# VectorE makes the second rest of the weight sums in the FFN tiles of half size

**Profile.** How to read it: one execution, slowest core, us unless ns; L and a number is a source line. 1 busy time by engine, 2 the same in 40 slices (tenths; PEclk the granted TensorE clock), 3 DMA queues, 4 the chain that set the end, 5 groups by cost and what they waited for, 6 DMA issues and landing times.

```text
span 2494.3 us, 38049 instructions
## 1 busy us (share of the span) xinstructions
PE 2453.1 (98%) x15238; PEld 2108.9 (85%) x15238; DVE 1707.4 (68%) x2563; ACT 1252.8 (50%) x1801; POOL 1353.4 (54%) x672
## 2 busy tenths in 40 slices
PE   9999999999999999999999999999999999999999
PEld 7899987777789999877877889999877777999987
DVE  7777752978587777586766677776587566777764
ACT  6333343668453333567455554333555685333343
POOL 3777744222457777446544357776444124777754
PEclk9999999999999999999999999999999999999999
DMA  4333343111323333222101123333332113333333
GB/s 151 102 102 102 102 135 93 60 60 52 102 89 106 102 102 104 83 85 85 52 28 35 52 94 106 103 104 108 97 93 85 43 37 99 102 102 102 102 103 126
DMA packets 61807, 223.65 MB, mean 90 GB/s; under 512 B 6720, under 2 KB 6848, under 8 KB 61504
## 3 DMA queue, kind: packets, MB, share of 16 engines
q1 hardware_dynamic: 60944, 218.07, 27.2%
q10 hardware_dynamic: 688, 3.15, 0.3%
HBM read 219.10 MB, written 2.10 MB: 89 GB/s over the span
## 4 chain that ended last, share of the span: by engine, by line
PE 79%; DVE 11%; ACT 5%; issue 3%; DMA 1%; POOL 1%; SPq 0%; DVEq 0%; ACTq 0%; POOLq 0%
PE ps L748 6%; PE ps L749 6%; PE ps L750 6%; PE ps L622 5%; PE ps L623 5%; PE ps L624 5%; PE ps L614 4%; PE ps L613 4%; PE ps L612 4%; PE ps L1105 2%; PE ps L1107 2%; PE ps L1106 2%; PE ps L1906 1%; PE ps L1908 1%; PE ps L1907 1%
## 5 line engine op out<-in xcount | busy, mean ns | idle before, releaser
L3084 POOL TENSOR_TENSOR w_lo<-raw,w_hi 128x1024 fp32r<-128x1024 f32 (+1 forms) x403 | 932.7, 2324 | 949.3 <-ACT w_hi L497 934.2
L497 ACT ACTIVATE w_hi<-raw 128x1024 fp32r<-128x1024 f32 (+1 forms) x405 | 396.2, 982 | 637.0 <-PE ps L614 396.7
L3091 POOL TENSOR_TENSOR t_lo<-t_sum,t_hi 128x1024 fp32r<-128x1024 f32 x142 | 340.8, 2423 | 60.5 <-DVE t_sum L864 37.2
L748 PE MATMUL ps<-mid_hi,w_hi 128*128 128x512 f32 x704 | 274.8, 390 | 0.5 <-DVE mid_lo L924 0.5
L749 PE MATMUL ps<-mid_lo,w_hi 128*128 128x512 f32 x704 | 274.7, 390 | 0.0
L750 PE MATMUL ps<-mid_hi,w_lo 128*128 128x512 f32 x704 | 273.9, 389 | 0.0
L622 PE MATMUL ps<-sx_hi,t_hi 128*128 128x256 f32 x852 | 241.8, 284 | 6.1 <-DVEq L965 3.9
L623 PE MATMUL ps<-sx_lo,t_hi 128*128 128x256 f32 x852 | 241.1, 283 | 0.0
L624 PE MATMUL ps<-sx_hi,t_lo 128*128 128x256 f32 x852 | 241.1, 283 | 0.0
L988 DVE SCALAR_TENSOR_TENSOR h<-ps,h 128x512 f32<-128x512 f32 x320 | 200.4, 684 | 32.3 <-PE ps L750 22.6
L502 ACT ACTIVATE t_hi<-t_sum 128x1024 fp32r<-128x1024 f32 x142 | 149.2, 1059 | 104.7 <-DVE t_sum L862 66.3
(11 more groups left out here) (464 smaller groups left out, 6417.7 us busy)
## 6 DMA issues: line engine op xcount, KB each, us to landing
raw<-in_units_dram SPq DMA_DIRECT2D x406, 512.0 KB, 3.6
h<-in_x_t_dram SPq DMA_DIRECT2D x4, 512.0 KB, 7.3
toep<-in_rel_table_dram ACTq DMA_DIRECT2D x1, 2048.0 KB, 7.7
out_dram<-h SPq DMA_DIRECT2D x3, 512.0 KB, 5.8
p_f<-in_p_t_dram ACTq DMA_DIRECT2D x2, 512.0 KB, 3.6
const<-in_constants_dram SPq DMA_DIRECT2D x1, 832.0 KB, 5.9
out_dram<-h SPq DMA_DIRECT2D x2, 256.0 KB, 3.7
vec<-in_vectors_dram SPq DMA_DIRECT2D x1, 137.5 KB, 2.2
```

Source lines behind the costliest of these rows:

```text
L497: nc.scalar.activation(w_hi[:, n % W_SLOTS, begin:], raw[:, n % RAW_SLOTS, begin:], ACT.Copy).then_inc(s_whi, 1)
L748: nc.tensor.matmul(out, hi, mid_hi[:, mid, :], start=(k == 0), stop=False)
L3084: nc.gpsimd.tensor_tensor(w_lo[:, n % W_SLOTS, begin:], raw[:, n % RAW_SLOTS, begin:], w_hi[:, n % W_SLOTS, begin:].bitcast(F32), ALU.subt ...
L3091: nc.gpsimd.tensor_tensor(t_lo[x % 2][part][:, :, :], t_sum[x % 2][part][:, :, :], t_hi[x % 2][:, 2 * part:2 * part + 2, :].bitcast(F32), ...
```

**Old kernel.**

| | before |
|---|---|
| time, median of 3 runs | 2495.87 us (2495.43 to 2496.24) |
| profiled execution: its own time / its span | 2496.05 us / 2494.3 us |
| TensorE (PE) busy | 2453.1 us, 98% |
| TensorE weight loads (PEld) busy | 2108.9 us, 85% |
| VectorE (DVE) busy | 1707.4 us, 68% |
| GpSimd (POOL) busy | 1353.4 us, 54% |
| ScalarE (ACT) busy | 1252.8 us, 50% |
| the rests of weight sums on GpSimd (L3091) | 142 instructions, 340.8 us, mean 2423 ns |
| chain that ended last | PE 79%, DVE 11%, ACT 5%, issue 3%, DMA 1%, POOL 1% |

**Computes.**

```python
def swiglu(h, w_gate, w_up, w_down):
    return (jax.nn.silu(h @ w_gate) * (h @ w_up)) @ w_down   # 1024 x 2816, 2816 x 1024

x = x + 0.5 * swiglu(rms_norm(x, ffn1_norm), ...)
x = x + hybrid_mixer(...)
x = x + 0.5 * swiglu(rms_norm(x, ffn2_norm), ...)
...
for i in range(2):          # the second block
    h = h + mixer_i(rms_norm_2(h, ln_mix[i]))
    h = h + swiglu_2(rms_norm_2(h, ln_ffn[i]), ffn_w_in[i], ffn_w_out[i])
    h = h + (p[i] @ ple_w_proj[i]) * jax.nn.sigmoid(rms_norm_2(h, ln_ple[i]) @ ple_w_gate[i])
```

**Modification.** GpSimd now makes only the first rest of a picked tile's weight sums. VectorE makes the second one, with a semaphore of its own, during the tile before: behind the eviction of up and ahead of the wait for the gate's activation. TensorE waits on the two semaphores instead of on two counts of one.

```diff
+        s_tlo2 = sem("second_weight_sum_rests_ready")
@@ pe_strassen
-            pe.wait_ge(s_tlo, 2 * x + 1)
+            pe.wait_ge(s_tlo, x + 1)
             ...
             sum_product(b, 1, summed(1), True)
             pe.wait_ge(s_free, up_free)
             sum_product(c, 0, summed(0), True)
-            pe.wait_ge(s_tlo, 2 * x + 2)
+            pe.wait_ge(s_tlo2, x + 1)
             pe.wait_ge(s_sv, 7 * x + 2)
             sum_product(b, 2, summed(2), False)
@@
+        def dve_weight_sum_rest(dve, x):
+
+            dve.wait_ge(s_tsum, 4 * x + 4)
+            dve.wait_ge(s_thi, 2 * x + 2)
+            nc.vector.tensor_tensor(t_lo[x % 2][1][:, :, :], t_sum[x % 2][1][:, :, :],
+                                    t_hi[x % 2][:, 2:4, :].bitcast(F32), ALU.subtract).then_inc(s_tlo2, 1)
@@ dve_ffn, plain(t)
+                if t + 1 in picked:
+                    dve_weight_sum_rest(dve, S_OF[n0 + TILE_UNIT[t + 1]])
                 dve.wait_ge(s_act1, gated + t + 1)
@@ dve_ffn, strassen(t)
                 nc.vector.tensor_tensor(up, up, rstd[:, :], ALU.mult).then_inc(s_sv, 1)
+                if t + 1 in picked:
+                    dve_weight_sum_rest(dve, x + 1)
                 dve.wait_ge(s_act1, gated + t + 1)
@@ GpSimd, split_to
                     if begin:
                         x = S_OF[n]
-                        for part in range(2):
-                            pool.wait_ge(s_tsum, 4 * x + 4)
-                            pool.wait_ge(s_thi, 2 * x + part + 1)
-                            nc.gpsimd.tensor_tensor(t_lo[x % 2][part][:, :, :], t_sum[x % 2][part][:, :, :],
-                                                    t_hi[x % 2][:, 2 * part:2 * part + 2, :].bitcast(F32), ALU.subtract).then_inc(s_tlo, 1)
+                        pool.wait_ge(s_tsum, 4 * x + 4)
+                        pool.wait_ge(s_thi, 2 * x + 1)
+                        nc.gpsimd.tensor_tensor(t_lo[x % 2][0][:, :, :], t_sum[x % 2][0][:, :, :],
+                                                t_hi[x % 2][:, 0:2, :].bitcast(F32), ALU.subtract).then_inc(s_tlo, 1)
```

**Effect.** The kernel needs nearly the same time, 0.4% more.

The changed kernel took 2506.64 us (median of 5 runs, 2505.12 to 2507.91), beside 2496.24 us before: 10.4 us more, a ratio of 1.004 with a 95% interval of 1.0029 to 1.0051. Its profiled execution took 2505.12 us, with a span of 2503.3 us, 9.0 us more than the span before.

What follows compares the result with a forecast made beforehand. TensorE, busy 98% of the span, was taken to set the pace; steady pairs absorb the delay and shorter start-up waits save 3.5 us: 2495.9 - 3.5 = 2492.4 us, between 2489 and 2501.

Steps and rivals of the forecast that it cites:

- a chain at the starts that gets 2.8 us shorter: Start of each FFN: without GpSimd's second rest, next unit's rest, load and VectorE's sums come sooner; chain 2.8 us shorter.
- the 5.1 us of waits: TensorE near FFN starts: 3.9 us waiting for VectorE's end of a tile, 1.2 us for GpSimd's rests; most should go.
- The 3.5 us of gain: FFN starts: the part of at most 5.1 us of TensorE's waits that the prediction took as saved.
- VectorE only 1.3 us longer at the starts: FFN starts: the new operation lengthens VectorE's work by 1.3 us, against 2.8 us taken from the chain.
- The 1.1 us that the prediction took for its own time: VectorE: one new operation takes about 1.1 us, like its same-size weight rest, a little more while GpSimd works.
- the steady pair: Picked tile and down piece: VectorE, about 1.3 us late if it waits for GpSimd, is absorbed, about 0.4 us spare.
- strongest way to the other side: All 71 picked tiles: VectorE's late end costs TensorE 0.2 us each, about 2510 us; chance of slower 0.19.

**Why the prediction was wrong.**

Forecast was 2492.4 us, 3.5 us faster; measured were 2506.64 us, 10.4 us slower than before.

**The main cause.** The new operation stands on VectorE ahead of the product with the gate, and there takes 1.61 us in the mean (1.52 us at least, up to 2.58 us at the starts). Its own part is 1.22 us, measured where it meets no work of GpSimd; the rest is a wait until GpSimd's first rest of the same sums ends. In a pair of a picked tile and a down piece, TensorE needs 15.54 us and VectorE had 1.6 us to spare before, in the median of the 71 pairs, of which 0.3 us is left. Near the start of an FFN VectorE is late to begin with, because the sums wait for a load (2.74 us of idle time ahead of them before, 3.04 us after). Before, it cost TensorE a wait of 1.3 us, which the spare time then made good. Now VectorE ends that tile about 2 us later and TensorE waits 3.3 to 3.6 us in three of the four FFNs. Around the end of each of these waits the granted clock fell to half for a while, worth about 1.7 us twice and 1.4 us once. In the profiled executions, 6.0 us more of waits ahead of the matmuls of the sum products and 3.1 us more of lower clock, net, make up 9.1 us, beside 9.0 us between the spans. What shows that it is VectorE's path: with the same 71 operations one place later, behind the product, the kernel took 2498.9 us, and VectorE had 1.2 us to spare. There the operation holds up no product, and it takes 1.22 us, as GpSimd's first rest is over. Both parts of the duration count: with GpSimd's first rest cut to a quarter the kernel took 2500.5 us, with VectorE's operation cut to a quarter 2501.4 us.

**The step that failed: a chain at the starts that gets 2.8 us shorter, so that most of the waits go.** The prediction followed GpSimd's chain at the start of an FFN and took 2.86 us out of it. But the next link, the rest of the next weight unit, also needs ScalarE's rounding of that unit. In ScalarE's program that stands behind the rounding of the hidden tile, which waits for VectorE's product with the gate, which the change put behind the new operation. GpSimd was free 2.5 us earlier and idled 3.38 us; it began at 72.11 instead of 71.23, and the sums of the second picked tile came 0.36 us later. With the operation behind the product, GpSimd began at 70.50 and the sums came about 1 us earlier than before: that much the operation ahead of the product had taken away, and even there the 2.8 us did not come. Besides, 1.2 us of the 5.1 us of waits that the prediction wanted to win back were a wait for the first rest, which stays on GpSimd: it was 1.2 us again. The 3.5 us of gain were never there.

**The second step that failed: VectorE only 1.3 us longer at the starts.** The operation took 2.54 us in the plain tile and 1.95 us in the first picked tile of the first FFN. It came early in GpSimd's first rest there and waited longer. (The 1.1 us that the prediction took for its own time was the part of an older weight rest that lay on the chain; the whole of that weight rest took 1.22 us.) In the first picked tile the product came 2.04 us later, and the wait grew by 1.98 us, from 1.33 to 3.31 us.

**What was right: the steady pair.** The prediction read that the delay is absorbed, with about 0.4 us to spare, and that the operation waits for GpSimd's first rest. The pairs kept their 15.54 us, with 0.3 us to spare. Its strongest way to the other side, 0.2 us in each of 71 tiles, was near in time (2510 us) by luck: the operation was slower beside GpSimd, as it had supposed, but the steady pairs of the changed kernel cost nothing, and its loss arose at the starts.

**What the prediction did not ask:** what spare time in the steady pairs is good for. It is what lets VectorE catch up after a late start. Taking the operation away from both start-up tiles of each FFN, and keeping it in the other 63, brought the waits there for VectorE's end of a tile back to 1.5 us or less, with no lower clock behind them, and still the kernel took 2502.8 us: VectorE, without spare time, no longer caught up, and TensorE waited in small pieces, also far into an FFN. In one such pair VectorE's path took 16.46 us, and the operation 2.25 us where a steady pair has 1.53. Counted from the start of one matmul to the start of the next, these waits are 6.7 us more than before, all of the 6.8 us by which the spans differ.

**The blocking between VectorE and GpSimd.** In all 71 tiles of the changed kernel the operation ends 1.08 to 1.09 us after GpSimd's first rest (69.81 behind 68.73, 85.83 behind 84.75), and it takes 1.22 us where the two don't overlap; products with the gate that read PSUM took 0.70 us each in all 71 tiles of before, 67 of them beside GpSimd's rests. The Trainium skill's page "SBUF — State Buffer" (section "Who interferes with whom") says that a VectorE instruction with two inputs in SBUF contends with a GpSimd instruction that reads SBUF. The same page of the Trainium skill (section "Summary: rules for kernel authors") says that the one that issues second is then blocked fully until the first one ends. The trace agrees with both, by the 1.08 us above.

**What stays open.** How much of the gain with the operation behind the product comes from the order and how much from its shorter time was not separated. The time doesn't follow the spare time of the steady pairs alone: the kernel with the operation behind the product and the one with the operation cut to a quarter both have 1.2 us, and took 2498.9 and 2501.4 us. The falls of the clock were not undone by themselves, so their share rests on the granted clock in the profile.

**What to carry to other kernels.**

Spare time of an engine off the critical path is not free: here 1.6 us in each pair was what made good a late start, and an operation that just fits in the steady state has spent it. When work is moved to an engine that works in order, follow what stands behind it on that engine, and behind that on the next in-order engine; an operation may cost little behind the result that others wait for and much ahead of it. A chain that gets shorter at one link is worth only what its next link's other input allows.

**What the runs showed of the hardware that was not expected.**

In all three places of the changed kernel a single wait of TensorE, 3.3 to 3.6 us long and within work that is dense otherwise, went with half the granted clock, right behind it or from its last 0.6 us on. It cost some 1.4 to 1.7 us more, nearly half as much again as the wait. The waits of 1.3 us in the same places of the kernel before were not followed by a lower clock. Those in between went either way: of three of 1.9 us in the kernel with the operation behind the product, two were followed by the lower clock.
